# The even layers of a hybrid decoder step rebuilt over 512-token tiles for four heads at once, with PSUM banks placed by the build

### What does this kernel compute?

```python
def mlstm_chunk(carry, inp):              # one chunk of 128 tokens, all heads
    C, n, m = carry                       # state of the chunk before
    q, k, v, ig, lf = inp
...
    S = jnp.einsum('bhtk,bhsk->bhts', q, k) * jnp.exp(D - m_t[..., None])
    a = jnp.exp(inter - m_t)
    num = a[..., None] * jnp.einsum('bhtk,bhkv->bhtv', q, C) + jnp.einsum('bhts,bhsv->bhtv', S, v)
    den = a * jnp.einsum('bhtk,bhk->bht', q, n) + jnp.sum(S, axis=-1)
    h = num / jnp.maximum(jnp.abs(den), jnp.exp(-m_t))[..., None]
...
    C_new = a_L[..., None, None] * C + jnp.einsum('bhs,bhsk,bhsv->bhkv', w_s, k, v)
    n_new = a_L[..., None] * n + jnp.einsum('bhs,bhsk->bhk', w_s, k)

def even_layer(x, pool_buf, C0, n0, m0, pos0, g_norm, w_in, b_gates, w_pool, pool_scale, g_head, w_out):
    z = rms_norm(x, g_norm) @ w_in        # p, q, k, v, o of 512 columns each, 8 gate columns
...
    h, C, n, m = mlstm(qh, kh, vh, ig, lf, C0, n0, m0)
    h = rms_norm(h, g_head)               # per head
    y_b = jax.nn.sigmoid(o) * h
    y_a, new_buf = pool_mixer(p, pool_buf, pos0, w_pool, pool_scale)  # trailing means of 2, 4, 8, 16 rows minus self
    y = jnp.concatenate([y_a, y_b], axis=-1) @ w_out
    return x + y, new_buf, C, n, m
```

### Which lines change?

The even layer is written anew for all four heads at once. Weights of the next even layer are asked for in the last block of the ConvFFN before it. Pooling goes over 512-token tiles, with the window sums on GpSimd. q and k are projected over 512 tokens, v and o over 128 tokens and four heads (512 columns); k with tokens on the partitions comes from TensorE transposes of the projected k. The decay weight is applied to v rather than to k, the head gain after the last transpose, and the square root of the head norm becomes a power on GpSimd. The sample tokens come once, between chunks 7 and 8, with their states in quarters of a head through three buffers. The half of the output projection that follows the heads runs tile by tile among the chunks. In all layers a PSUM bank is now asked for by name only, and the scheduler places it in one of the eight when its first operation is ordered, in its own estimated time.

```diff
+    def placed(self):
+        x = self.bank.psum[self.bank.place]
+        for f in self.steps:
+            x = f(x)
+        return x
...
+    def bank(self):
+        b = Bank(len(self.banks), self.psum)
+        self.banks.append(b)
+        return b
...
         while len(order) < n:
+            open_at = sorted((idle_at[p], p) for p in range(len(holder)) if holder[p] is None or todo[holder[p].n] == 0)
             best = None
             for e in self.ENG:
+                fe = free[e]
                 for i in cand[e]:
-                    s = max(free[e], ready_at[i])
+                    s = max(fe, ready_at[i])
+                    k = len(ops[i].opens)
+                    if k:
+                        if len(open_at) < k:
+                            continue
+                        s = max(s, open_at[k - 1][0])
                     if best is None or (s, i) < best[:2]:
                         best = (s, i, e)
...
             op.fin = s + op.busy + op.lat
+            for b, (_, p) in zip(op.opens, open_at):
+                if holder[p] is not None:
+                    op.deps |= set(holder[p].users)
+                holder[p] = b
+                b.place = p
+            for b in of_bank.get(i, ()):
+                todo[b.n] -= 1
+                if op.fin > idle_at[b.place]:
+                    idle_at[b.place] = op.fin
             order.append(i)
...
-def even_layer(ctx, e, l):
...
-    def gates_gen():
...
-    def pool_gen():
...
-    def head_gen(h):
...
-    def post_gen(h):
...
-        def down(tile, wfn, rhs, nfc):
+        def down(tile, wfn, rhs, nfc, bankf=None):
             (t0, tn), = TILES[tile]
+            bankf = bankf or bankD
             if tile < 4:
                 for dc in range(8):
-                    ps = bankD()
+                    ps = bankf()
                     mmg(ps[:, 0:512], [(wfn(fc, dc), rhs(fc, 512)) for fc in range(nfc)])
...
                 kk[0] += 1
-                psA, psU = PS[k % 2], PS[2 + k % 3]
...
                             odd_pre(l + 1)
+                        else:
+                            even_pre(l + 1)
...
+        def even_pre(l):
+            e = l // 2
+            Win, Wout = D["w_in_even"][e], D["w_out_even"][e]
+            wgt = AR.alloc("wgt", [128, 8, 8], BF16, top=True)
+            wpl = AR.alloc("wpl", [128, 4, 128], BF16, top=True)
+            PRE[("e", l)] = dict(p=ring8(Win[:, 0:512]), wgt=wgt, wpl=wpl)
+            S.dma("pool", ld, wgt, Win[:, 2560:2568].rearrange("(c p) f -> p c f", p=128), **NCD)
+            S.dma("pool", ld, wpl, D["w_pool"][e].rearrange("g c d -> c g d"))
+            PRE[("e", l)]["q"] = ring8(Win[:, 512:1024])
+            PRE[("e", l)]["wa"] = dload(Wout[0:512, :])
...
+        def even(e, l):
+            DS, GG = shared()
+            Win, Wout = D["w_in_even"][e], D["w_out_even"][e]
+            E_ = PRE.pop(("e", l))
+            wp, wgt, wpl, wq, wa = E_["p"], E_["wgt"], E_["wpl"], E_["q"], E_["wa"]
+            wk = ring8(Win[:, 1024:1536])
+            wv = ring8(Win[:, 1536:2048])
...
+            def bank():
+                gb[0] += 1
+                return S.bank()
...
+            def pool(tile):
+                (t0, tn), = TILES[tile]
+                ya = YAS if tile == 4 else GG[tile % 2]
...
+                    for k in range(g + 1):
+                        sh = 2 ** k
+                        lo = 2 * sh - 1
+                        dst = SAB[k % 2]
+                        if tile == 4:
+                            tt("pool", sv(dst)[:, :, lo:19], sv(src)[:, :, lo:19], sv(src)[:, :, lo - sh:19 - sh], ALU.add)
+                        else:
+                            tt("pool", dst[:, lo:527], src[:, lo:527], src[:, lo - sh:527 - sh], ALU.add)
+                        src = dst
+                    if tile == 4:
+                        stt(dd[:, 0:64].rearrange("p (s t) -> p s t", t=4), sv(src)[:, :, 15:19], 1.0 / w, sv(pt)[:, :, 15:19], ALU.mult, ALU.subtract)
...
+                down(tile, lambda fc, dc: wa[:, fc, dc * 128:(dc + 1) * 128], lambda fc, cn: ya[:, fc, 0:cn], 4, bank)
...
+            ones4 = mkap(onesF, 0, [4, [0, 512]])
+            Q_B, Q_G, Q_M, Q_R, Q_E = range(5)
+            TM = AR.alloc("TM", [128, 5, 17, 4], F32)
...
+            def proj_qk(tile):
...
+                for h in range(4):
+                    ps = bank()
+                    mmg(ps[:, 0:tn], [(wq[:, dc, 128 * h:128 * h + 128], H[:, dc, t0:t0 + tn]) for dc in range(8)])
+                    act(qt[:, h, 0:tn], ps[:, 0:tn], AF.Copy)
+                    ps = bank()
+                    mmg(ps[:, 0:tn], [(wk[:, dc, 128 * h:128 * h + 128], H[:, dc, t0:t0 + tn]) for dc in range(8)])
+                    cp("act", kt[:, h, 0:tn], ps[:, 0:tn])
+
+            gates(0)
+            pool(0)
+            gates(1)
+            gates(4)
+            pool(1)
+            gates(2)
+            pool(4)
+            pool(2)
+            proj_qk(0)
+            gates(3)
+            gates_end()
+            pool(3)
+            PO = AR.alloc("PO", [80, 512], F32)
...
+            PD = [AR.alloc("PD%d" % i, [128, 8, 8], F32) for i in range(2)]
+            rs_, _ = ring_next()
+            C0q = [rs_[:, 1024 * i:1024 * i + 1024].bitcast(F32).rearrange("p (s v) -> p s v", s=4) for i in range(3)]
...
+            def proj_vo(c):
...
+                vc, vw, so = Vc[i % 2], Vw[i % 2], SO[i % 4]
+                ps = bank()
+                mmg(ps[0:tn, :], [(H[:, dc, t0:t0 + tn], wv[:, dc, :]) for dc in range(8)])
+                pv = ps[0:tn, :].rearrange("p (h v) -> p h v", h=4)
+                act(vc[0:tn, :, 0:128], pv, AF.Copy)
+                tt("dve", vw[0:tn, :, 0:128], pv, mkap(WS, 4 * c, [tn, [1, 4], [0, 128]]), ALU.mult)
+                cp("pool", vw[0:tn, :, 128], WS[0:tn, c, :])
+                ps = bank()
+                mmg(ps[0:tn, :], [(H[:, dc, t0:t0 + tn], wo[:, dc, :]) for dc in range(8)])
+                act(so[0:tn], ps[0:tn, :].rearrange("p (h v) -> p h v", h=4), AF.Sigmoid)
+                return vc, vw, so
...
+            def intra(c, kk2, sp):
+                t0, tn = CH[c]
+                qt, kt, x0 = (QTS, KTS, 0) if c == 16 else (QTB[(c // 4) % 2], KTB[(c // 4) % 2], 128 * (c % 4))
+                psS = eb()
+                mms([(psS[0:tn, h * 128:h * 128 + tn], kt[:, h, x0:x0 + tn], qt[:, h, x0:x0 + tn]) for h in range(4)])
+                mask = causal if c < 16 else bmask[:, :, :].rearrange("p s r -> p (s r)")
+                for h in range(4):
+                    stt(sp[0:tn, h, 0:tn], psS[0:tn, h * 128:h * 128 + tn], EG[0:tn, c, h:h + 1], mask[0:tn, 0:tn], ALU.mult, ALU.mult)
+                psK = eb()[:, :].bitcast(BF16)
+                trs([(psK[0:tn, h * 128:h * 128 + 128], kt[:, h, x0:x0 + tn], identB) for h in range(4)])
+                cp("act", kk2[0:tn].rearrange("p h k -> p (h k)"), psK[0:tn, 0:512])
+                return qt, x0
...
+            def evict_p(c, psP, h0, nh, ppb, pd, j):
+                tn = CH[c][1]
+                pv = psP[0:tn, 0:129 * nh].rearrange("p (h v) -> p h v", h=nh)
+                act(ppb[0:tn, h0:h0 + nh, :], pv[:, :, 0:128], AF.Copy)
+                tt("dve", pd[0:tn, 0, 4 * j + h0:4 * j + h0 + nh], pv[:, :, 128], SC[0:tn, c, h0:h0 + nh], ALU.mult)
+                for h in range(nh):
+                    act(pv[:, h, 0:128], pv[:, h, 0:128], AF.Square, accum=pd[0:tn, 1, 4 * j + h0 + h:4 * j + h0 + h + 1])
...
+            def post(c0, n, pd, outs, ybt):
...
+                tt("dve", v(3), v(2), dr(1), ALU.mult)
...
+                tt("dve", v(4), v(4), v(1), ALU.mult)
+                ts("dve", v(4), v(4), 1.0 / 128, ALU.mult, EPS, ALU.add)
+                tt("pool", v(5), v(4), mhalf[0:tn, 0:w], ALU.pow)
+                tt("dve", v(5), v(3), v(5), ALU.mult)
+                for j, (ppb, so) in enumerate(outs):
+                    for h in range(4):
+                        stt(so[0:tn, h, :], ppb[0:tn, h, :], pd[0:tn, 5, 4 * j + h:4 * j + h + 1], so[0:tn, h, :], ALU.mult, ALU.mult)
...
+                    psY = eb()[:, :].bitcast(BF16)
+                    trs([(psY[:, h * 128:h * 128 + tn], so[0:tn, h, :], identB[0:tn, 0:tn]) for h in range(4)])
+                    tt("dve", ybt(j), psY[:, 0:512].rearrange("p (h t) -> p h t", h=4)[:, :, 0:tn], mkap(ghead, 4 * e, [128, [1, 4], [0, tn]]), ALU.mult)
+
+            def out_b(tile, yb):
...
+                norm(gffn[:, l, :], tile)
+
+            def chunk(c, vo):
+                vc, vw, so = vo
+                kk2, sp, ppb, pd = Kk, Sp[c % 2], PPb[c % 3], PD[(c // 2) % 2]
+                qt, x0 = intra(c, kk2, sp)
+                psU = [eb(), eb()]
+                for q in range(2):
+                    mms([(psU[q][:, 129 * i:129 * i + 129], kk2[:, 2 * q + i, :], vw[:, 2 * q + i, :]) for i in range(2)])
+                for q in range(2):
+                    psP = eb()
```

(156 more changed lines are left out.)

747 lines of the change are left out of this document (242 added, 505 removed).

### Where does the old version spend its time?

How to read it: one execution, slowest core, us unless ns; L and a number is a source line. 1 busy time by engine, 2 the same in 40 slices (tenths; PEclk the granted TensorE clock), 3 DMA queues, 4 the chain that set the end, 5 groups by cost and what they waited for, 6 DMA issues and landing times.

```text
span 3416.0 us, 58505 instructions; the slowest of 8 cores (3406.8 to 3416.0 us)
## 1 busy us (share of the span) xinstructions
PE 3073.8 (90%) x19931; PEld 1573.2 (46%) x19931; DVE 2322.0 (68%) x4462; ACT 972.8 (28%) x2243; POOL 718.2 (21%) x1463
## 2 busy tenths in 40 slices
PE   5688889999999989999987878999999998999998
PEld 3246644444444444444433655444444444444444
DVE  3567787667676576667676777766767566666766
ACT  3224442222233222222331444322223322222222
POOL 2002112222221022222210121222222101222221
PEclk7798999999999999999998988999999999999999
DMA  8023222214211132123122222221311213211302
GB/s 166 4 40 52 64 47 34 34 18 76 38 27 23 25 59 39 21 39 45 20 32 37 45 62 50 40 39 21 60 30 26 47 15 62 39 20 28 52 32 79
DMA packets 160045, 144.16 MB, mean 42 GB/s; under 512 B 41574, under 2 KB 136942, under 8 KB 159724
## 3 DMA queue, kind: packets, MB, share of 16 engines
q0 software_dynamic: 112608, 96.77, 19.7%
q1 hardware_dynamic: 46496, 43.42, 4.2%
q10 hardware_dynamic: 652, 0.24, 0.0%
HBM read 217.16 MB, written 20.73 MB: 70 GB/s over the span
## 4 chain that ended last, share of the span: by engine, by line
PE 73%; DVE 13%; issue 6%; POOL 3%; ACT 2%; DMA 1%; ACTq 0%; DVEq 0%; POOLq 0%; SPq 0%
PE ps L943 69%; DVE arena L918 7%; DVE arena L907 4%; POOL arena L914 2%; ACT arena L903 2%; PE ps L963 2%; DMA arena<-w_in_even 1%; PE ps L1142 1%; POOL arena L907 1%; PE ps L1234 1%; PE ps L1069 1%; PE ps L955 1%; DVE arena L925 1%; DVE arena L1366 0%; DVEq L258 0%
## 5 line engine op out<-in xcount | busy, mean ns | idle before, releaser
L943 PE MATMUL ps<-arena 128*128 128x512 bf16 (+4 forms) x14992 | 2843.4, 348 | 151.4 <-DVE arena L907 75.2
L943 PEld LDWEIGHTS ps<-arena 128*128 128x128 bf16 (+1 forms) x14992 | 1327.2, 99 | 1508.3 <-issue 261.9
L907 DVE TENSOR_TENSOR arena<-arena,ps 128x512 f32<-128x512 f32 (+4 forms) x1394 | 897.2, 668 | 461.1 <-PE ps L943 331.1
L903 ACT ACTIVATE arena<-arena 128x512 f32<-128x512 f32 (+6 forms) x860 | 481.6, 570 | 1352.7 <-DVE arena L918 1038.8
L918 DVE SCALAR_TENSOR_TENSOR arena<-arena 128x512 f32<-128x512 f32 (+3 forms) x1032 | 636.6, 635 | 211.8 <-POOL arena L914 186.5
L903 ACT ACTIVATE arena<-ps 128x512 f32<-128x512 f32 (+7 forms) x1165 | 452.0, 417 | 943.3 <-PE ps L943 855.8
L914 POOL TENSOR_SCALAR arena<-arena 128x512 f32<-128x512 f32 (+1 forms) x440 | 315.5, 720 | 1026.6 <-ACT arena L903 1024.4
L918 DVE SCALAR_TENSOR_TENSOR arena<-arena,ps 128x129 f32<-128x129 f32 (+2 forms) x576 | 261.7, 512 | 20.5 <-PE ps L963 19.8
L907 POOL TENSOR_TENSOR arena<-arena 128x4 f32<-128x4 f32 (+6 forms) x104 | 136.7, 1316 | 526.2 <-DVE arena L911 244.4
L925 POOL COPY arena<-arena 128x2 f32<-128x2 f32 (+3 forms) x648 | 134.1, 209 | 387.7 <-DVE arena L918 208.6
L963 PE MATMUL ps<-arena 128*128 128x128 f32 (+10 forms) x869 | 131.0, 279 | 87.8 <-DVE arena L918 26.9
(11 more groups left out here) (42 smaller groups left out, 522.7 us busy)
## 6 DMA issues: line engine op xcount, KB each, us to landing
arena<-w_ffn_gate POOLq DMA_DIRECT2D x20, 1024.0 KB, 10.5
arena<-w_ffn_up POOLq DMA_DIRECT2D x20, 1024.0 KB, 14.0
arena<-w_ffn_down POOLq DMA_DIRECT2D x20, 1024.0 KB, 9.4
arena<-xp SPq DMA_DIRECT2D x16, 512.0 KB
arena<-w_in_even POOLq DMA_DIRECT2D x32, 256.0 KB, 5.4
arena<-sc SPq DMA_DIRECT2D x32, 256.0 KB
oc_s<-arena SPq DMA_DIRECT2D x32, 256.0 KB
arena<-w_in_odd POOLq DMA_DIRECT2D x8, 1024.0 KB, 11.8
```

The costliest lines, as they stand in the source:

```text
L903: S.op("act", lambda e: e.activation(out=out, in_=in_, func=func, **kw), reads=aps(in_, bias, scale), writes=aps(out, accum))
L907: S.op(eng, lambda e: e.tensor_tensor(out=out, in0=in0, in1=in1, op=op), reads=[in0, in1], writes=[out])
L943: inst = e.matmul(out, lhsT=l, rhs=r, start=(i == 0), stop=(i == n - 1))
```

### How fast was the old version?

| | before |
|---|---|
| time, median of 3 runs | 3418.66 us |
| profiled execution: time | 3417.55 us |
| profiled execution: span of the slowest core | 3416.0 us |
| spans of the eight cores | 3406.8 to 3416.0 us |
| granted TensorE clock, mean by core | 0.954 to 0.957 |
| TensorE (PE) busy | 3073.8 us, 90% |
| VectorE (DVE) busy | 2322.0 us, 68% |
| ScalarE (ACT) busy | 972.8 us, 28% |
| GpSimd (POOL) busy | 718.2 us, 21% |

### What happened to the run time?

Run time went down by 4.6%.

The kernel takes 3260.59 us, the median of 4 runs (3242.45 to 3281.48), against 3418.48 us: a ratio of 0.954, 95% interval 0.947 to 0.962, so 158 us less. In some executions the cores of one die, or of both, show a lower granted clock and take some per cent longer; the ratios, and the times given for the experiments, are of the others. The profiled execution took 3263.02 us; its slowest core is core 4.

The account below looks back on a forecast made before the run. It took the even layers' first stage to be held by waits for VectorE and the heads by two engines on small pieces: 100 us and 70 us saved, 3418.7 - 170 = about 3249 us; predicted 3250 us, range 3150 to 3360 us.

Parts of the forecast that it names:

- The banks placed by the build: All layers other than the even ones: TensorE nearly full already, so nothing was counted for the placed banks.
- The first stage of an even layer: Gates and pooling: held by waits for VectorE; 380 matmuls take 86 us, 100 us a layer allowed; 100 us saved in both.
- The heads: Even layers' second stage: two engines on small pieces; 512 wide matmuls, 116 us, 185 us a layer reckoned; 70 us saved.
- The sample step: Even layers: nearly serial, three buffers, 16 quarters at 4.2 us, 68 us, of which other matmuls hide about 25.
- The way to the other side: Sample step blocks chunk 8 at 12 us a quarter; both layers lose 250 us more, about 3499 us; slower given 0.07.

### Why was the prediction right in its time and wrong in its reason?

The time forecast was 3250 us, in a range of 3150 to 3360 us; 3260.59 us was measured. The sum behind it had 170 us from the rewritten even layer and nothing from the banks; measured were some 145 us from the banks alone and 11 to 14 us more with the rewrite. That two errors of like size cancelled is luck.

The main cause of the measured outcome is that the build now places the PSUM banks while it orders the instructions. The old even layer with nothing but this takes 3272 and 3275 us; the rewritten even layer with fixed banks takes 3588 us with one turn and 3602 us with two sets, against 3418 us before. The rewrite pays only on top of placed banks, some 11 to 14 us by these times; by one core each, 21 and 9 us in the even stages. Two things hide more: four cores of the profiled change spent 161 us each at a granted clock of 0.81 (last section), and the slowest of the other four spans 3239.6 us, 30 us under the slowest with the old layer and placed banks (3269.4 us); and with the window sums back on VectorE the new kernel takes 3222 us, 50 us less than the old layer with placed banks.

- "The banks placed by the build touch all other layers, where TensorE is nearly full already; I count nothing there." This is the step that failed, by some 145 us: 28 us in each odd layer and 59 and 41 us in the two old even layers with their ConvFFN, less some 9 us at the other two ConvFFNs and the end. Two things were overlooked. The odd layers were not full: their TensorE stood idle 20 of 214 us and ran at a granted clock of 0.94; after, 187 us at 1.00. And the mechanism acts in the even layers too: a bank named in the program ties its next user, in the program's order, to the last reader of the one before, even when other banks are free, and the build puts TensorE's work in an order that respects this. So a projection that could fill a gap is held behind an eviction. Letting every user have all eight banks is not enough: with one fixed turn over all eight outside the even layers the old kernel took 4065 us, since the next tile's projections then came behind the down projection, and TensorE waited for VectorE's product before each down projection, 359 us in the four ConvFFNs where it was 19 us. That is one fixed order; whether another comes near the placed banks was not tried.

- The first stage of an even layer (gates and pooling) was said to be held by waits for VectorE, and pooling by tiles with the sums on GpSimd to let projections fill them: 100 us saved. The waits were there, but what kept other matmuls out of them was the banks. With placed banks and the old pooling, TensorE was busy 145.5 of the 180 us in which it had been busy 122.3. The move to GpSimd was a cost: back on VectorE, the new kernel took 3222 us, 39 us less, of which 18 lie in the even stages against a core at full clock, and a sum of 526 elements took 0.71 us in place of 1.29. The Trainium skill, GPSIMD Engine Reference, section "Engine selection", has two-input elementwise work about twice as slow on GpSimd; the trace has 1.8 times.

- The heads were said to be held by two engines on small pieces, so that 512-column matmuls, with k projected once and transposed, save 70 us. (The terms do not give 70: 230 us a layer, in place of 240 and 250 plus 25 of output half, is 55 us with that half counted once, 80 with it counted in both layers.) The pieces were not what held them. Projecting k a second time, 29 us of matmuls a layer in place of 8 us of transposes, left the time where it was (in a kernel whose last chunk of a layer multiplies by other weights), while the mean granted clock rose from 0.959 to 0.971 by core to 0.974 to 0.981. All in all TensorE is busy 2991 us in the change and 3018 us in the old layer with placed banks. That the wide q, k, v and o projections save any time of their own was not tried apart.

- The sample step was said to become a nearly serial stretch of 68 us, of which other matmuls hide 25. This held in length: it lasts from about 290 to 367 us of the span, 77 us. More of it was hidden: TensorE is busy for 50.75 us of it, at a granted clock of 0.76, so 26 us are idle where the forecast left 43. What was not foreseen is its longest wait: while the states are loaded, the scheduler lets the ConvFFN's first weights start. Three lines from the timeline of GpSimd and one from TensorE's, core 4:

```profile
324.59 0.99 POOL L215 DMA_DIRECT2D arena<-w_ffn_gate  x1 [0.52 <-DMA arena<-sc]
327.73 0.94 POOL L215 DMA_DIRECT2D arena<-w_ffn_up  x1 [0.53 <-issue]
...
346.55 0.62 POOL L496 CAST arena<-arena 128x512 bf16<-128x512 f32 x1 [13.05 <-DMA arena<-sc]
348.61 2.15 PE L514 MATMUL ps<-arena 128*64 128x129 bf16 x17 [16.29 <-DVE arena L489]
```

  GpSimd waited 13 us for the next quarter's states, and TensorE stood idle for 16.3 us until 348.6 us. The core's DMA engines were full meanwhile (a mean busy share of 1.02 from 328 to 348 us). That the weight loads delay the states is a reading of this and was not tried.

- The way to the other side was a sample step of 12 us a quarter that blocks chunk 8, for 3499 us. It did not come to this: 77 us for 16 quarters are 4.8 us each. Chunk 8 was held up all the same, but only in part: its first two heads ran at 321.5 us, its last two at 368.6 us.

Open: how much of the gain is the changed order of the instructions and how much the bank waits themselves; both come with the placement, and no run separates them. The rewrite's own 11 to 14 us are uncertain too: the old layer with placed banks has two times only, and runs of the change lie 39 us apart.

The Trainium skill, Perfetto Trace Analysis, section "Optimizing Tensor Performance", says that independent matmul groups should rotate through different PSUM banks, and section "Matmul Optimizations" that all eight should be used. The kernel with one turn over all eight does both outside the even layers and is 19% slower, so the measurement decides: here rotating over all banks did not help by itself, and what the turn made of the order of the matmuls cost more.

### What carries over to other kernels?

Where several streams of work share PSUM, a fixed bank name is a hidden dependency: let whatever orders the instructions choose a free bank at that moment, and where TensorE stands idle, ask which ready matmul could have run and what holds it back, since the wait in the profile names only what the next instruction waited for. When a change joins two parts, price each part alone, also the one that looks like plumbing; a sum that comes out right proves neither. Waits that end on a busy engine are no proof that its work should move to a slower one: here the sums were better left on VectorE once other matmuls could fill the waits.

### What did the runs show of the hardware?

In the profiled execution of the change, two cores of eight, 4 and 5, kept a lower granted clock for 161 us after the first even layer, in the ConvFFN, although TensorE was idle there for no more than 1 us in 120. Cores 2 and 3 did the same for 162 us after the second even layer. Windows of 480 to 600 us, core 0 and then core 4, and of 2060 to 2180 us, core 2:

```profile
480.00:600.00 120.00, 118.88 (x637) 55.18 (x636) 77.78 (x123) 25.62 (x45) 27.73 (x73) 1.00 0.17 28
...
480.00:600.00 120.00, 119.11 (x537) 51.83 (x546) 69.30 (x107) 23.49 (x41) 24.93 (x65) 0.81 0.18 28
...
2060.00:2180.00 120.00, 119.20 (x538) 51.79 (x545) 67.66 (x104) 22.07 (x38) 23.86 (x62) 0.81 0.19 28
```

This 0.81 is no mixture of full and half clock, between which these traces otherwise change: it is 0.81 in every 20 us from 460 to 600 us on core 4, and 1.00 again from 620 us, with TensorE busy all the while. The profiled executions of the other kernels have no such stretch. Core 4 loaded weights 546 times where core 0 did so 636 times, and its first even stage with ConvFFN took 948.5 us against 925.1 us on core 1; on cores 2 and 3 the second took 902 and 901 us against 875 us. Cores 0 and 4 went through the same sample step at a like clock before (0.84 from 300 to 420 us on both), so what set them apart isn't known. Busy time does not show it, since a matmul at a lower clock counts as busy all the same: the granted clock and the counts do.
